# First layer's expert router in a two-layer hybrid backbone: four tiles routed one at a time, and the first pass's row products of three tiles moved ahead of the last tile's routing

## Chip, cores and metric

One Trainium2 chip, one core. The metric is the device time of one execution in microseconds (us). All data are float32.

## What is computed

Two layers over 256 context and 256 latent tokens of width 1024. Layer 0 mixes the tokens with a bidirectional state-space scan, layer 1 with differential attention. After each mixer comes a grouped mixture of 16 experts. The change touches the first layer's mixture alone, which runs over all 512 tokens. Cut to what matters:

```python
def grouped_moe(h, router_w, router_b, w_gate, w_up, w_down):
    scores = sigmoid(h @ router_w)                 # (512, 16)
    biased = scores + router_b
    grp = biased.reshape(t, 4, 4)
    grp_score = sum(top_k(grp, 2))                 # best group, then two experts inside it
    masked = where(best group, grp, -inf)
    idx = top_k(masked, 2)
    combine = scores at idx, normalised to sum 1
    for e in range(16):
        u = silu(h @ w_gate[e]) * (h @ w_up[e])
        out += combine[:, e] * (u @ w_down[e])
```

with h = modulate(rmsnorm(x + gate * mixer output), shift, scale).

## The kernel before

The 512 tokens are four tiles of 128, one token per partition. The program is written by hand as one instruction stream for each engine, with semaphores between them; the order in each stream is the order of execution.

**Last projection of the first mixer.** `wout_tensor` makes eight products, number n for tile t = n mod 4 and half n // 4 of the 1024 columns; each is 16 matmuls of 512 columns (`wout_part`, L1279), and the trace counts each such matmul as two rows. `wout_vector` adds each to the residual `X` (L1347, L1349). Tile t of `X` is finished with product 4 + t.

**Norm.** For a finished tile, ScalarE sums the squares (`square`, L548), GpSimd makes the reciprocal root (L572, L573), VectorE makes the modulated rows in two steps (`tile_mid`, L591, and `tile_out`, L599), which ScalarE stores to `moe_h_d` for later gathers (`store_rows`). TensorE transposes the unscaled tile (`Norm.tensor`, L614), and ScalarE and VectorE copy the halves out (`evict`, L566).

**Router.** Logits come from the transposed tile in two products: `logits_quarters` (L1646) and, after a copy by ScalarE (L1653), `logits_part` (L1659, the pick). `route_vector` then picks the two experts of each token on VectorE: a shift (L1712), ScalarE's sigmoid (L1690), and some twenty small instructions from L1719 to L1747. It runs for three parts: tile 0, tiles 1 and 2 together, tile 3. The masks M of which token chose which expert are ready when the last part ends.

**Placement.** `router_tensor` counts on TensorE each token's rank in its expert (L1668 to L1670). `place_vector` makes from ranks the 0/1 mask of the first group of tokens (`mask0`, signal FIRST), the table of groups (signal AB), and the order of the experts (PERM). `tokens_product` (L2068) then makes the first group's 128 tokens, transposed, as 8 x 4 matmuls of 128 columns (8 column blocks, 4 tiles, rows of the tile against its mask). `index_tensor` (L1678, 8 matmuls) gives the token numbers of the other nine groups; VectorE casts them (L1813, signal IDX), and `place_rest` runs to the signal WEIGHTS (L1850). GpSimd gathers the rows of the other groups from `moe_h_d` by those numbers, the first two gathers on IDX, the others as buffers come free.

**Experts.** Ten groups of 128 tokens; each has a gate product, an up product and a down product (L1962), 16 passes of 512 columns each, of which every expert takes the partitions of its tokens. The 48 weight matrices (2 MB each) come in a fixed sequence, numbered here from 0, through SyncE's queue (`sync_first`, `sync_rest`, L162) into ten buffers. Numbers 3 and 4 wait for the first half of the last projection product (`wo_mm` 8), 5 and 6 for its end, 7 for the last pick, 8 for the first group's row products and for all four stores of rows, 9 for WEIGHTS, and the others for a buffer's last product.

After the tenth group, GpSimd gathers the experts' rows back (L2481), VectorE weighs and adds them (L2516, L2522), and TensorE adds the last group's rows.

`keep_busy` (L313) issues matmuls of the identity that nobody reads.

## Time and profile before

| what | value |
|---|---|
| median of 3 runs | 1264.57 us (1264.36 to 1264.97) |
| the profiled execution | 1264.94 us |
| its span, first to last instruction | 1263.2 us |
| TensorE busy | 1215.7 us, 96% of the span |
| VectorE busy | 598.3 us, 47% |
| ScalarE busy | 376.9 us, 30% |
| GpSimd busy | 239.8 us, 19% |
| mean granted TensorE clock | 0.995 of full |
| DMA traffic | 348.00 MB, 275 GB/s over the span |

Busy time is an average over stages with different limits, and the fillers of `keep_busy` count as busy TensorE. The first layer's experts lie between about 559 and 790 us of the span, the stretch that the change touches between about 512 and 568 us. The engines are named PE (TensorE), PEld (its weight loads), DVE (VectorE), ACT (ScalarE), POOL (GpSimd) and SPq (SyncE's DMA queue) in the rows.

### The profile page before, as it was taken

The page shows a single profiled execution, that of the slowest core. Times are in us where ns is not written, and L with a number is a line of the kernel's source. Part 1 is how long each engine was busy: PE and PEld are TensorE (multiplying, and loading weights), DVE is VectorE, ACT ScalarE, POOL GpSimd, SP SyncE. Part 2 cuts the span into 40 slices and gives each one's busy share as a digit, 9 for nine tenths or more (in the row PEclk, how much of TensorE's full clock was granted, in tenths as well). Part 3 has the DMA queues.
Part 4 walks back from the last instruction along what each step waited for, and adds up shares of the span by engine and source line. Part 5 has one row for each costly group of instructions (what it writes and reads, how often), then busy time and mean ns, then how long its engine had stood idle before and what let it go on. Part 6 is the DMA issues. An engine that isn't in the chain of part 4 may idle for free. (4 is left out here: it accounts for less than half of the span.)

```text
span 1263.2 us, 15224 instructions
## 1 busy us (share of the span) xinstructions
PE 1215.7 (96%) x6051; PEld 577.2 (46%) x6051; DVE 598.3 (47%) x924; ACT 376.9 (30%) x714; POOL 239.8 (19%) x192
## 2 busy tenths in 40 slices
PE   5999999999999999989999999899999899999997
PEld 3444454554555444563433332444445555444423
DVE  2458477676876323561111121856767665232223
ACT  3335667666778000220100100410116521000000
POOL 1002356546556300000000002110200300000000
PEclk8999999999999999999999999999999999999999
DMA  9544544555317973389999999976148346999997
GB/s 303 185 138 150 198 146 156 202 203 196 117 56 268 343 262 149 143 357 425 426 428 426 429 427 416 392 282 232 68 174 366 122 185 247 426 426 426 426 423 274
DMA packets 87312, 348.00 MB, mean 275 GB/s; under 512 B 9697, under 2 KB 40849, under 8 KB 70465
## 3 DMA queue, kind: packets, MB, share of 16 engines
q1 hardware_dynamic: 81984, 328.92, 66.9%
q10 hardware_dynamic: 2743, 9.11, 1.8%
q0 software_dynamic: 2512, 8.97, 1.8%
q8 instruction: 49, 0.80, 0.3%
q14 instruction: 24, 0.20, 0.0%
HBM read 337.81 MB, written 9.17 MB: 275 GB/s over the span
## 5 line engine op out<-in xcount | busy, mean ns | idle before, releaser
L1962 PE MATMUL psum<-ring,arena 128*32 128x512 f32 (+2 forms) x1280 | 311.9, 596 | 1.6 <-DVE arena L2293 1.6
L911 PE MATMUL psum<-hT,ring 128*128 128x512 f32 x384 | 172.5, 600 | 1.7 <-ACT hT L460 1.7
L1962 PEld LDWEIGHTS psum<-ring,arena 128*32 128x32 f32 (+2 forms) x1280 | 95.3, 126 | 157.7 <-issue 153.3
L2899 PE MATMUL psum<-ring,hT 128*128 128x512 f32 x320 | 139.4, 593 | 1.0 <-ACT hT L2657 1.0
L1279 PE MATMUL psum<-ring 128*128 128x512 f32 x256 | 112.8, 596 | 0.6 <-issue 0.6
L923 PE MATMUL psum<-hT,ring 128*128 128x512 f32 x256 | 112.5, 592 | 0.0
L911 PEld LDWEIGHTS psum<-hT,ring 128*128 128x128 f32 x384 | 70.7, 190 | 86.4 <-issue 84.7
L2899 PEld LDWEIGHTS psum<-ring,hT 128*128 128x128 f32 x320 | 59.9, 190 | 74.1 <-issue 72.5
L1135 DVE SCALAR_TENSOR_TENSOR arena<-arena,X 128x512 f32<-128x512 f32 x96 | 87.9, 916 | 3.4
L1962 PE MATMUL psum<-arena 128*64 128x512 f32 (+1 forms) x256 | 88.4, 594 | 0.0
L1962 PE MATMUL psum<-spare,arena 128*64 128x512 f32 (+1 forms) x192 | 84.8, 594 | 0.0
L2229 ACT ACTIVATE arena<-psum 128x512 f32<-128x512 f32 x17 | 18.2, 1068 | 204.1 <-PE psum L1962 204.1
L1073 ACT ACTIVATE ring<-ring,dts 128x128 f32<-128x128 f32 x256 | 76.5, 387 | 0.5
L1279 PEld LDWEIGHTS psum<-ring 128*128 128x128 f32 x256 | 47.7, 190 | 59.3 <-issue 58.1
L923 PEld LDWEIGHTS psum<-hT,ring 128*128 128x128 f32 x256 | 47.4, 190 | 53.6 <-issue 53.6
L2278 DVE TENSOR_TENSOR arena<-arena,psum 128x512 f32<-128x512 f32 x17 | 18.1, 1064 | 107.6 <-PE psum L1962 107.6
L1231 POOL TENSOR_TENSOR arena<-arena 128x512 f32<-128x512 f32 x15 | 43.3, 2889 | 81.2 <-DVE arena L1182 81.2
L1962 PE MATMUL psum<-hT,arena 128*32 128x512 f32 (+2 forms) x160 | 56.4, 593 | 0.4 <-DMA hT<-in_moe_w_gate 0.4
L2988 ACT ACTIVATE arena<-psum 128x512 f32<-128x512 f32 x20 | 11.9, 597 | 114.3 <-PE psum L2899 114.3
L1221 POOL TENSOR_TENSOR arena<-arena,dts 128x512 f32<-128x512 f32 x32 | 37.6, 1196 | 32.7 <-ACT arena L1055 32.7
L1212 POOL TENSOR_TENSOR ring<-ring,arena 128x512 f32<-128x512 f32 x16 | 20.3, 1271 | 116.3 <-ACT ring L1066 113.2
L548 ACT ACTIVATE arena<-X 128x1024 f32<-128x1024 f32 x10 | 10.6, 1059 | 100.9 <-DVE X L1349 82.1
(388 smaller groups left out, 1694.2 us busy)
## 6 DMA issues: line engine op xcount, KB each, us to landing
ring<-in_moe_w_up SPq DMA_DIRECT2D x20, 2048.0 KB, 16.9
ring<-in_moe_w_down SPq DMA_DIRECT2D x19, 2048.0 KB, 21.1
ring<-in_moe_w_gate SPq DMA_DIRECT2D x18, 2048.0 KB, 13.2
ring<-in_ssd_w_in SPq DMA_DIRECT2D x18, 1024.0 KB, 8.0
ring<-acs_d SPq DMA_DIRECT2D x16, 1024.0 KB, 4.8
spare<-in_ada_w SPq DMA_DIRECT2D x16, 1024.0 KB, 5.0
arena<-in_ada_w SPq DMA_DIRECT2D x27, 512.0 KB, 5.6
ring<-in_da_w_in SPq DMA_DIRECT2D x6, 2048.0 KB, 18.0
```

Source lines behind the costliest of these rows:

```text
L911: mm = pe.matmul(psum[:, bank, :], w_[:, k, c0:c0 + P], hT[:, k, :], start=(k == 0), stop=(k == KD - 1))
L923: mm = pe.matmul(psum[:, 1, :], zw[b % 2][:, k, (i % 2) * P:(i % 2 + 1) * P], hT[:, k, :], start=(k == 0), stop=(k == KD - 1))
L1073: m = act.activation(x_, x_, ACT.Relu, scale=-1.0, bias=ebias[:, b:b + 1])
L1135: ins = v.scalar_tensor_tensor(out=o, in0=u_[:, :, tap:tap + SEG], scalar=cols[:, t_:t_ + 1], in1=o, op0=ALU.mult, op1=ALU.add)
L1212: pool.tensor_tensor(out=ec[:, 0:2], in0=ec[:, 0:2], in1=c4[:, 0:2].broadcast_to([P, 2, 2, P]), op=ALU.mult).then_inc(ec_ready, 1)
L1221: pool.tensor_tensor(out=XW[:, :, n, :].rearrange("p c (h e) -> p c h e", h=2), in0=xtok[:, i % 2].rearrange("p c (h e) -> p c h e", h=2), ...
L1231: step(pool.tensor_tensor(out=ysq, in0=z_, in1=z_, op=ALU.mult))
L1279: mm = pe.matmul(psum[:, wout_bank(n), :], yT[:, k, t * P:(t + 1) * P], slot((4 + k // KD, k // KD)[half], KD)[:, k % KD, :], start=(k == ...
L1962: mm = pe.matmul(psum[rows, dst, :], lhsT[:, k, rows], weight(s_, a, k, part), start=(k == 0), stop=(k == a - 1))
L2229: act.activation(by_down(u[:, n % 2, :]), as_made(psum[:, 2, :]), ACT.Silu).then_inc(s["silu"], 1)
L2278: v.tensor_tensor(out=by_down(u[:, j, :]), in0=by_down(u[:, j, :]), in1=as_made(psum[:, 3, :]), op=ALU.mult).then_inc(s["u_ready"], 1)
L2899: mm = pe.matmul(psum[:, 4 + m_ % 2, :], hT[:, k, t * P:(t + 1) * P], slot(qkv_slot[n], KD)[:, k, :], start=(at_k == 0), stop=(at_k == KD ...
```

## The change

The router's parts become the four tiles. `EARLY` work is made for tiles 0 to 2 while the last tile is normalised and routed: their ranks (`rank_early`), their masks (`early_mask`), and the row products of the first group (`tokens_early`), 24 of the 32, which accumulate in two PSUM banks that `open_banks` has begun with a product against zeros. When the last tile is routed, its rank, its mask and its 8 products remain. The rows of the last tile move from VectorE to GpSimd (`pool_tile`, three instructions in place of two). `index_tensor` goes behind the first group's gate product, the second group's transposes behind its up product, and four fillers stand in place of ten behind the ranks.

```diff
@@ class Norm
+            def pool_tile(self, pool, step, n):
+                t = self.tiles[n]
+                c = (0 if t < 2 else 1) - self.conds[0]
+                by_k = "p (q k) -> p q k"
+                pool.wait_ge(self.s["h_ready"], self.at["h_ready"] + n)
+                step(pool.tensor_tensor(out=self.mid, in0=self.src[:, t, :], in1=self.A[:, c, :], op=ALU.mult))
+                step(pool.tensor_scalar(self.mid, self.mid, rstd[:, t:t + 1], None, ALU.mult))
+                pool.tensor_tensor(out=self.rows[n].rearrange("p (k q) -> p q k", k=KD), in0=self.mid.rearrange(by_k, k=KD),
+                                   in1=self.S[:, c, :].rearrange(by_k, k=KD), op=ALU.add).then_inc(self.s["h_ready"], 1)
@@ wout_tensor
                 else:
-                    wout_part(pe, n, 0, 4)
+                    wout_part(pe, n, 0, 1)
+                    moe0.logits_quarters(pe, 1)
+                    wout_part(pe, n, 1, 4)
+                    moe0.logits_part(pe, 1)
                     moe0.norm.tensor(pe, (2,))
                     wout_part(pe, n, 4, KD).then_inc(wo_mm, 1)
-                    wout_part(pe, n, KD, KD + 2)
-                    moe0.logits_quarters(pe, 1)
-                    wout_part(pe, n, KD + 2, KD + 3)
-                    moe0.logits_part(pe, 1)
+                    wout_part(pe, n, KD, KD + 1)
+                    moe0.logits_quarters(pe, 2)
+                    wout_part(pe, n, KD + 1, KD + 3)
+                    moe0.logits_part(pe, 2)
...
             pe.wait_ge(wo_added, 7)
-            keep_busy(pe, 4, 6)
+            moe0.rank_early(pe)
+            moe0.open_banks(pe)
             moe0.norm.tensor(pe, (3,))
             keep_busy(pe, 4, 3)
-            moe0.logits_quarters(pe, 2)
-            keep_busy(pe, 4, 2)
-            moe0.logits_part(pe, 2)
-            keep_busy(pe, 4, 18)
+            moe0.logits_quarters(pe, 3)
+            moe0.tokens_early(pe, 0, 0, 4)
+            moe0.logits_part(pe, 3)
+            moe0.tokens_early(pe, 0, 4, KD)
+            for t in range(1, TT - 1):
+                moe0.tokens_early(pe, t, 0, KD)
@@ wout_vector
-                if half:
+                if half and t < TT - 1:
                     moe0.norm.tile_mid(v, step, t)
-                    if t < TT - 1:
-                        moe0.norm.tile_out(v, t)
-                    else:
-                        moe0.norm.evict(v, t, 1)
-                if n in (5, 6):
-                    moe0.route_vector(v, step, n - 5)
-            moe0.norm.tile_out(v, TT - 1)
-            moe0.route_vector(v, step, 2)
+                    moe0.norm.tile_out(v, t)
+                if half and t == TT - 1:
+                    v.wait_ge(wo_added, 2 * TT)
+                    moe0.early_mask(v, step)
+                    moe0.norm.evict(v, t, 1)
+                for p in {5: (0,), 6: (1, 2)}.get(n, ()):
+                    moe0.route_vector(v, step, p)
+            moe0.route_vector(v, step, TT - 1)
@@ class Moe
-                self.mask0 = carve(arena, 8704, nt, P)
+                self.mask0 = carve(arena, 8704 if self.masked else 12288, nt, P)
-                self.parts = ((0, 1), (1, 3), (3, 4)) if nt == 4 else ((0, 1), (1, 2))
+                self.parts = tuple((n, n + 1) for n in range(nt))
+                self.early = nt - 1 if nt == TT else 0
@@ router_tensor
-                pe.matmul(psum[:, 6, 0:nt * NE], self.strict, self.m.rearrange(flat), start=True, stop=False)
-                pe.matmul(psum[:, 6, 0:nt * NE], ones, self.pre.rearrange(flat), start=False, stop=True)
+                self.rank_products(pe, self.early, nt)
                 pe.matmul(psum[:, 6, 128:128 + NE], ones, self.t16[:, 0, :], start=True, stop=True).then_inc(s["rank_mm"], 1)
-                keep_busy(pe, 5, 10)
+                keep_busy(pe, 5, 4 if self.early else 10)
+
+            def rank_early(self, pe):
+                pe.wait_ge(*self.routed("M_EARLY"))
+                self.rank_products(pe, 0, self.early).then_inc(self.s["rank_mm"], 1)
+
+            def tokens_early(self, pe, n, k0, k1):
+                pe.wait_ge(*self.routed("EARLY"))
+                for k in range(k0, k1):
+                    pe.matmul(psum[:, k // 4, (k % 4) * P:(k % 4 + 1) * P], self.norm.rows[n][:, k * P:(k + 1) * P], self.mask0[:, n, :],
+                              start=False, stop=False)
+
+            def open_banks(self, pe):
+                for bank in range(2):
+                    pe.matmul(psum[:, bank, :], self.strict, self.pre[:, 0, 0:1].broadcast_to([P, NB]), start=True, stop=False)
@@ place_vector, before the groups' table is multiplied out
+                if self.early:
+                    v.wait_ge(self.norm.s["h_ready"], self.norm.at["h_ready"] + self.nt)
...
+            def early_mask(self, v, step):
+                v.wait_ge(self.s["rank_mm"], self.at["rank_mm"] + 1)
+                self.first_mask(v, step, 0, self.early)
@@ tokens_product
+                if self.early:
+                    pe.wait_ge(self.norm.s["h_ready"], self.norm.at["h_ready"] + self.nt)
                 for k in range(KD):
-                    for t in range(self.nt):
+                    for t in range(0 if n else self.early, self.nt):
@@ tensor
                 self.tokens_in(pe, 0, 0)
-                if not self.masked:
+                self.gate_or_up(pe, 0, 0, 0)
+                if self.masked:
+                    self.tokens_in(pe, 1, 1)
+                    self.gate_or_up(pe, 0, 0, 1)
+                else:
                     self.index_tensor(pe)
-                self.gate_or_up(pe, 0, 0, 0)
-                self.tokens_in(pe, 1, 1)
-                self.gate_or_up(pe, 0, 0, 1)
+                    self.gate_or_up(pe, 0, 0, 1)
+                    self.tokens_in(pe, 1, 1)
@@ gpsimd
             moe0.norm.pool(pool, step)
+            moe0.norm.pool_tile(pool, step, TT - 1)
             moe0.router_pool(pool)
```

`first_mask` is the five instructions that made `mask0` in `place_vector`, now for a range of tiles. ScalarE's copies of logits and its sigmoids follow the four parts in the same order. The second layer's router keeps its instructions.

TensorE between the last projection product and the first group's index products. Before (L313 fillers, L614 transposes, L1646 and L1659 logits, L1668 to L1670 ranks, L2068 row products, L1678 index):

```order
L614 MATMUL psum<-ident,X 128x128 x8
L313 MATMUL psum<-ident 128x128 x3
L1646 MATMUL psum<-hT,arena 32x128 x8
L313 MATMUL psum<-ident 128x128 x2
L1659 MATMUL psum<-arena 128x16
L313 MATMUL psum<-ident 128x128 x18
L1668 MATMUL psum<-arena 128x64
L1669 MATMUL psum<-arena,small 128x64
L1670 MATMUL psum<-arena,small 128x16
L313 MATMUL psum<-ident 128x128 x10
L2068 MATMUL psum<-arena 128x128 x32
L1678 MATMUL psum<-arena 128x10 x8
```

Now, with the changed file's line numbers (L1686 and L1687 ranks, L1704 the opened banks, L620 transposes, L1659 and L1672 logits, L1698 early row products, L1680 counts):

```order
L1686 MATMUL psum<-arena 128x48
L1687 MATMUL psum<-arena,small 128x48
L1704 MATMUL psum<-arena 128x512 x2
L620 MATMUL psum<-ident,X 128x128 x8
L313 MATMUL psum<-ident 128x128 x3
L1659 MATMUL psum<-hT,arena 32x128 x8
L1698 MATMUL psum<-arena 128x128 x4
L1672 MATMUL psum<-arena 128x16
L1698 MATMUL psum<-arena 128x128 x20
L1686 MATMUL psum<-arena 128x16
L1687 MATMUL psum<-arena,small 128x16
L1680 MATMUL psum<-arena,small 128x16
```

The fillers gave way to row products; 4 fillers, the last 8 row products and the gate product follow, and only then the index products.

VectorE from the last addition to the last tile's routing. Before:

```order
L1347 SCALAR_TENSOR_TENSOR arena<-psum,small,arena 128x512 [waits wo_added,wo_mm,dve_step]
L1349 TENSOR_TENSOR X<-X,arena 128x512 [waits dve_step]
L591 TENSOR_TENSOR arena<-X,arena 128x1024 [waits wo_added]
L566 COPY hT<-psum 128x4x128 [waits norm_h_T,dve_step]
L599 SCALAR_TENSOR_TENSOR arena<-arena,small 128x128x8 [waits norm_rst]
L1712 SCALAR_TENSOR_TENSOR arena<-psum,small,arena 128x16 [waits norm_rst,moe_logits_mm,norm_h_ready]
L1719 TENSOR_TENSOR arena<-arena 128x16 [waits moe_sig]
```

Now (L1857 to L1861 make the early mask, L1745 is the shift):

```order
L1359 SCALAR_TENSOR_TENSOR arena<-psum,small,arena 128x512 [waits wo_added,wo_mm,moe_route_done]
L1361 TENSOR_TENSOR X<-X,arena 128x512 [waits dve_step]
L1857 SCALAR_TENSOR_TENSOR arena<-psum,arena 128x6 [waits moe_rank_mm,wo_added]
L1858 TENSOR_TENSOR arena<-psum,arena 128x6 [waits dve_step]
L1859 SCALAR_TENSOR_TENSOR arena<-arena 128x6 [waits dve_step]
L1861 TENSOR_TENSOR arena<-arena 128x384 [waits dve_step]
L566 COPY hT<-psum 128x4x128 [waits norm_h_T]
L1745 SCALAR_TENSOR_TENSOR arena<-psum,small,arena 128x16 [waits norm_rst,moe_logits_mm]
L1752 TENSOR_TENSOR arena<-arena 128x16 [waits moe_sig]
```

The two instructions on 1024 columns left this engine, four for the early mask came.

GpSimd behind the last tile's reciprocal root, now:

```order
L572 TENSOR_SCALAR small<-small 128x1 [waits norm_sumsq]
L573 TENSOR_TENSOR small<-small 128x1 [waits pool_step]
L581 TENSOR_TENSOR arena<-X,arena 128x1024 [waits norm_h_ready]
L582 TENSOR_SCALAR arena<-arena,small 128x1024 [waits pool_step]
L583 TENSOR_TENSOR arena<-arena 128x128x8 [waits pool_step]
L1939 DMA arena<-moe_h_d,arena 128x1024 [waits moe_route_done,moe_rows_stored1,moe_rows_stored0]
```

The three instructions of 1024 columns stand between the root and the first gather.

## Rows read from the trace of the kernel before

**Rows 1.** Timeline of TensorE's weight loads, 779 to 792 us; in brackets idle time before, and releaser.
```profile
781.73 0.30 PEld L1962 LDWEIGHTS psum<-ring,arena 128*64 128x64 f32 x4 [1.70 <-DMA ring<-in_moe_w_down]
```

**Rows 2.** Stretches: length, busy us (PE, PEld, DVE, ACT, POOL), clock, DMA share, GB/s.
```profile
528.00:554.00 26.00, 22.54 (x190) 18.00 (x189) 19.01 (x72) 2.85 (x7) 0.73 (x2) 1.00 1.01 411
554.00:556.00 2.00, 2.00 (x20) 2.00 (x20) 1.75 (x8) 0.60 (x1) 0.00 (x0) 1.00 0.45 180
556.00:558.00 2.00, 2.00 (x21) 2.00 (x20) 1.91 (x4) 0.00 (x0) 0.00 (x0) 1.00 0.00 0
558.00:560.00 2.00, 2.00 (x19) 1.79 (x19) 0.90 (x4) 1.88 (x2) 0.00 (x0) 1.00 0.70 131
560.00:568.00 8.00, 7.63 (x40) 2.87 (x36) 2.67 (x15) 1.25 (x2) 2.06 (x2) 1.00 0.95 394
568.00:776.00 208.00, 207.22 (x1094) 76.44 (x1094) 31.66 (x45) 20.03 (x28) 6.55 (x7) 1.00 1.01 427
780.00:783.50 3.50, 3.42 (x8) 0.58 (x9) 1.00 (x5) 0.00 (x0) 1.99 (x3) 0.51 1.02 399
```

**Rows 3.** Timeline of SyncE's DMA issues: weight matrices 4, 8 and 9.
```profile
527.45 0.43 SPq L162 DMA_DIRECT2D ring<-in_moe_w_gate  x1
...
558.09 0.33 SPq L162 DMA_DIRECT2D arena<-in_moe_w_down  x1
563.32 0.36 SPq L162 DMA_DIRECT2D arena<-in_moe_w_gate  x1
```

**Rows 4.** Timeline of VectorE: last tile's routing (shift to end), and the cast of IDX.
```profile
543.12 0.23 DVE L1712 SCALAR_TENSOR_TENSOR arena<-psum,small,arena 128x16 f32<-128x16 f32 x1
543.63 0.17 DVE L1719 TENSOR_TENSOR arena<-arena 128x16 f32<-128x16 f32 x1 [0.28 <-ACT arena L1690]
...
544.04 0.17 DVE L1724 TENSOR_TENSOR arena<-arena 128x8 f32<-128x8 f32 x1
...
547.46 0.17 DVE L1747 TENSOR_TENSOR arena<-arena 128x16 f32<-128x16 f32 x1
...
559.73 0.17 DVE L1813 CAST arena<-psum 128x9 int32<-128x9 f32 x1 [1.04 <-PE psum L1678]
```

**Rows 5.** Timeline of TensorE, from the last projection to the first gate product.
```profile
531.03 4.54 PE L1279 MATMUL psum<-ring 128*128 128x512 f32 x10
...
538.98 1.09 PE L614 MATMUL psum<-ident,X 128*128 128x128 f32 x8 [2.07 <-DVE X L1349]
...
540.97 0.64 PE L1646 MATMUL psum<-hT,arena 128*32 128x128 f32 x16 [0.22 <-DVE hT L566]
...
550.69 7.31 PE L2068 MATMUL psum<-arena 128*128 128x128 f32 x64
557.84 1.85 PE L1678 MATMUL psum<-arena 128*128 128x10 f32 x16
559.62 0.64 PE L1962 MATMUL psum<-spare,arena 128*64 128x512 f32 x1
```

**Rows 6.** Timeline of GpSimd: last tile's reciprocal root, and the first gather.
```profile
540.47 0.54 POOL L573 TENSOR_TENSOR small<-small 128x1 f32<-128x1 f32 x1
...
560.80 1.10 POOL L1887 DMA_INDIRECT arena<-moe_h_d,arena  x1 [19.78 <-DVE arena L1813]
```

**Rows 7.** Timelines of GpSimd and VectorE around 315 us, in the scan.
```profile
314.01 2.54 POOL L1214 TENSOR_TENSOR ring<-ring,arena 128x1024 f32<-128x1024 f32 x1
...
314.82 2.01 DVE L1169 TENSOR_TENSOR X<-X,arena 128x256 f32<-128x256 f32 x1
```

**Rows 8.** Durations (min/median/max ns) of that VectorE line, of that GpSimd line, and a GpSimd group.
```profile
L1169 DVE TENSOR_TENSOR X<-X,arena x32: 424/510/2356, 135.8 to 420.8; 128x256 f32<-128x256 f32 x32
...
L1214 POOL TENSOR_TENSOR ring<-ring,arena x16: 2351/2360/2816, 110.5 to 403.2; 128x1024 f32<-128x1024 f32 x16
...
L1627 POOL CAST arena<-arena 128x256 f32<-128x256 int32 x1 | 0.4, 413 | 0.0
```

**Rows 9.** Timeline of VectorE behind the tenth group: the gathered rows' first weighing.
```profile
790.61 0.75 DVE L2516 TENSOR_SCALAR hT<-hT,arena 128x1024 f32<-128x1024 f32 x1 [9.50 <-DMA hT<-moe_y_d,arena]
```

More of the change, by code:

```diff
@@ L1744, in route_vector @@
                 for n in range(n0, min(n1, nt - 1)):
-                    step(tt(out=self.pre[:, n + 1, :], in0=self.pre[:, n, :], in1=self.m[:, n, :], op=ALU.add))
+                    ins = tt(out=self.pre[:, n + 1, :], in0=self.pre[:, n, :], in1=self.m[:, n, :], op=ALU.add)
+                    if n + 1 == self.early:
+                        ins.then_inc(s["route_done"], 1)
+                        v.wait_ge(*self.routed("M_EARLY"))
+                    else:
+                        step(ins)
                 if n1 == nt:
@@ L1767, in over_k @@
                     return x_.rearrange("p (o t) e -> p o t e", o=1).broadcast_to([P, 2, nt, NE])
[L1769 to L1774 removed]
+                self.first_mask(v, step, self.early, nt)
                 step(stt(out=self.key, in0=counts, scalar=float(NE), in1=self.tab[:, 0, :], op0=ALU.mult, op1=ALU.add))
@@ L3251, in _ @@
             moe0.norm.store_rows(act, 1)
+            moe0.logits_out(act, 1)
             moe0.norm.square(act, 2)
```

49 lines of the change are left out of this document (27 added, 22 removed).

## The prediction

> **What bounds the kernel now.** Read first what the end of the first layer's experts waited for. The last down product found its second weight matrix missing and stood 1.70 us until the transfer landed [rows 1]. Then the stretches [rows 2]: from 568 to 776 us the transfers run at 427 GB/s with a share of 1.01 while TensorE is busy 207.2 of 208 us. Both are full, but the one that waits at the end is TensorE. So a microsecond that TensorE saves at the front is not a microsecond saved: the weights still arrive at the rate of the queue, and what counts is when that queue is empty. It is empty once, just where the change works: share 0.45 in 554 to 556 us, 0.00 in the next two, 0.70 in the next two, 0.95 from 560 to 568 [rows 2]. That is 1.1 + 2.0 + 0.6 + 0.4 = 4.1 us of lost transfer. The reason stands in SyncE's issues [rows 3]: matrix 8 goes out at 558.09, behind the row products, and matrix 9 at 563.32, behind the signal WEIGHTS. Everything that the change can give passes through these 4.1 us.
>
> **The change, part by part.** All against the profiled execution.
>
> 1. *Start of the stream.* In the last projection product, tile 1's quarters and pick now stand ahead of the half that releases matrices 3 and 4 (number 4 at 527.45, [rows 3]). Quarters of one tile take 0.64 us [rows 5]; the pick, two short passes at the 0.12 us of an index pass (16 in 1.85, [rows 5]), 0.25. From there to 554 us the share is 1.01 [rows 2], so the stream up to matrix 7 ends 0.9 us later.
>
> 2. *The last addition.* Tiles 1 and 2 were routed in one go; now each takes what the last tile took, from the shift at 543.12 to the end of the masks at 547.63, 4.51 us [rows 4]. Tile 2's pick stands five matmuls before the end of the projection, and five take 4.54 us [rows 5]; the projection ends near 535.7, as before plus the shuffling, so tile 2 is routed from about 531.4 to 535.95. The two additions then end at about 537.5. Before, the transposes waited 2.07 us for them until 538.98 [rows 5]. That is 1.45 us won.
>
> 3. *To the last tile's shift.* TensorE first makes the early ranks (0.6) and opens two banks with 512 columns each (two of the five matmuls above: 1.75). The transposes start at 538.4, so 0.6 us of the 1.45 are left. Transposes, copies and quarters take it to 540.9; four early products of 0.23 each (7.31 for 32, [rows 5]) and the pick follow, and the shift comes at about 542.1, one microsecond earlier than 543.12. VectorE's early masks (some 1.2 us) lie beside the transposes, and the two long instructions that left VectorE stood right in front of the shift; this is where the rows' move helps.
>
> 4. *The rows on GpSimd, and what they do to VectorE.* The reciprocal root ended at 541.01 [rows 6] and moves with the addition to 539.55. Three instructions of 128x1024 follow. For two inputs the nearest row is 2.36 us [rows 8]; for the one with a scalar I take four times the cast of 256 columns, 1.65, with 2.36 as its upper bound; the third writes with a stride, 2.4 to 4.0, and I take 2.4. They collide with routing. At 314.01 a GpSimd instruction of that size ran 2.54 us; a VectorE instruction with two operands in SBUF, 0.42 at its fastest, started at 314.82 and lasted 2.01 us, to just behind the other's end [rows 7, 8]. So routing, nearly all of it such small instructions, runs one instruction in each gap. L1719 is ready at 542.6, inside the second GpSimd instruction (542.0 to 543.7), and runs at its end; then the third goes to 546.3, and L1723 behind it. The rest, from L1724 on, takes 3.59 us [rows 4]. The masks M are ready at 546.6 + 3.6 = 550.15, not 547.63: **2.5 us later**. Bounds: 546.6 if nothing blocks, 552.5 with the upper prices.
>    That the middle instruction, with one SBUF input, holds VectorE's reads like the others is not in the rows; without it M comes 1.65 earlier. The Trainium skill ("SBUF — State Buffer", Who interferes with whom) says that a VectorE instruction with two SBUF inputs contends with any GpSimd instruction that reads SBUF, the later one waiting it out; by that the 550.15 stands. For two inputs each the trace agrees, 2.01 us in place of 0.42 [rows 7, 8].
>
> 5. *From M to the gate.* Before, 12.0 us: 3.06 for ranks, masks and ten fillers, 7.31 for 32 row products, then a copy under the index products; the gate at 559.62 [rows 5]. Now about 2.0 (six fillers of 0.23 fewer, a mask of one tile), and 8 products, 1.83; the copies of the second half lie beside the gate's first passes. Gate at M + 4.0 = 554.1, **5.5 us earlier**. 20 of the 24 early products (4.6 us) lie beside routing and cost nothing.
>
> 6. *What is late next.* The index products stand behind the gate product: 16 passes of 512 columns, 7.0 us by five matmuls (ten passes) in 4.54, plus 1.85. The cast of IDX comes at M + 12.9 = 563.0, not 559.73 [rows 4]; **3.3 us later**. With it go the first gather, 560.80 to 564.1 [rows 6], and, 3.6 behind the cast as before, WEIGHTS and matrix 9, 563.32 to 566.6 [rows 3]. Queued behind matrix 9 on SyncE are all others.
>
> 7. *The queue.* The stream ends at 555.8 (step 1). Matrix 8 waits for the row products (554.0) and for the last rows' store, which GpSimd releases near 546.4 and which ends with the stream; it moves from 556.5 to 561.4 (2.1 MB at 427 GB/s). Then the queue is empty until the first gather's rows, about 565.1, and half empty until matrix 9: idle 0.7 + 3.7 + 0.3 = 4.7 us in place of 4.1. With the late start the stream is 0.9 + 0.6 = **1.5 us later**, and so is the last down product.
>
> 8. *Behind it.* VectorE starts on gathered rows at 790.61 [rows 9], which does not hang on the last matrix; TensorE's part meets it a few instructions later. Between none and all of the 1.5 hides there; I take half, 0.8. Sum: +0.7 us on 1264.94, 1265.6; the median stands 0.37 below the profiled execution: **1265.3**. The 5.5 us of step 5 vanish because TensorE reaches matrix 9 sooner and waits for it.
>
> **Rivals.**
> *VectorE is not held* (masks at 546.6). Then the cast comes at 559.5, the gathers fill the queue behind matrix 8, and of the 4.7 us idle only 0.7 stay: 0.9 + 0.7 - 4.1 = -2.5, 1262.1; up to 1 less if rows are also gathered back sooner. For it: routing has instructions with fewer operands, and only two of three GpSimd instructions must fit the rows. Against: the 2.01 us of [rows 7]. 0.25.
> *TensorE is the bound after all* and keeps the 5.5 us: 1259.1. Against it stands the 1.70 us wait [rows 1]. 0.06.
> *TensorE's clock, slower.* Between the last early product (546.6) and M TensorE has nothing, 3.5 us by the forecast; no filler is left there. The longest wait here that cost no clock is 2.07 us [rows 5]; after shorter waits and the 1.70, the granted clock was 0.51, so the lower level of 1.2 GHz, for 3.5 us [rows 1, 2]. It decides when M is past 551 and ranks, row products and half the gate run at half speed: the gate at 557, the cast at 566, the first gathered rows at 568. Matrix 8 then waits until 557.4, the queue is idle 7.5 us, and the stream 0.9 + 7.5 - 4.1 = 4.3 later; 0.8 hides: 1268.1. 0.13. The same fall with M at 550 costs about 1.2 and stays in the forecast.
> *The change does not do what it says*: openings, early ranks and the later pick eat step 3, so that the shift stays at 543.1. One microsecond more than the forecast, 1266.3, and in its range.
>
> **How the numbers follow.** Forecast 0.56, its own range 1263.5 to 1267.2 (masks 549 to 551.5, the clock either way); the others as given. 0.2% of this time, 2.5 us, is about what a measurement of this kernel can tell from no change: under 1262.05 is faster, over 1267.1 slower. Faster is TensorE's case and somewhat over half of the first rival's, 0.21; slower the clock's case and the edge of the forecast, 0.15; the rest, 0.64, is within. The range of 1261.6 to 1267.3 leaves out TensorE's case, the low edge of the first rival, and most of the clock's.
>
> **What would show it.** The gate product 5 to 6 us earlier in the span; L1752 and L1756 (the old L1719 and L1723) lasting about one and 2.5 us; L581 to L583 at 2.4, 1.65 and 2.4; the cast of IDX and matrix 9 later by about 3; an empty queue between matrix 8 and the first gather; and a weight load waiting for matrix 9 before the second group's gate. Wrong would be: routing of the last tile in 4.5 us, a queue without a hole, or a last down product that finds its weights.

## The result and the profile after

The changed kernel takes 1268.55 us (median of 6 runs, 1267.5 to 1271.56) against 1264.69 us of the kernel before on the same chip: ratio 1.0028, 95% interval 1.0018 to 1.0037. It is 0.28% slower, more than the 0.2% that can be told here. The forecast was 1265.3, its range ended at 1267.3.

The profiled execution took 1267.5 us, the fastest of the six, span 1265.8. It was 1.17 us ahead of the one before long before the change begins (an addition of the last projection starts at 458.82, not 459.99 us), by chance of the start. Its times are read below with 1.17 added where they stand against the old ones.

TensorE of the changed kernel, from the early row products (L1698) to the second group; a line in brackets ends an idle time:

```profile
540.83 4.71 PE L1698 MATMUL psum<-arena 128*128 128x128 f32 x40
548.07 0.40 PE L1686 MATMUL psum<-arena 128*128 128x16 f32 x2 [2.53 <-DVE arena L1785]
...
549.87 3.68 PE L2122 MATMUL psum<-arena 128*128 128x128 f32 x16
553.49 0.64 PE L2014 MATMUL psum<-spare,arena 128*64 128x512 f32 x1
...
560.50 1.95 PE L1711 MATMUL psum<-arena 128*128 128x10 f32 x16
...
569.41 1.09 PE L2088 MATMUL psum<-ident,arena 128*128 128x128 f32 x8
570.79 1.06 PE L2014 MATMUL psum<-ring,arena 128*32 128x512 f32 x6 [0.30 <-issue]
576.72 1.06 PE L2014 MATMUL psum<-arena 128*32 128x512 f32 x1 [4.86 <-DMA arena<-in_moe_w_gate]
...
585.67 0.66 PE L2025 MATMUL psum<-ident,arena 128*128 128x128 f32 x4
```

The gate product starts at 553.49 instead of 559.62 [rows 5], the index products come behind it, and then there is a new wait: 4.86 us for matrix 9. Two groups took twice their time: the 8 row products 3.68 us (1.83 by the old ones, [rows 5]) and the passes from 576.72 on, 1.06 us each instead of 0.59. The stretches, columns as in [rows 2], say why:

```profile
528.00:554.00 26.00, 22.99 (x150) 16.88 (x140) 18.11 (x70) 3.74 (x9) 8.29 (x5) 0.93 0.97 409
549.87:553.49 3.62, 3.62 (x18) 3.40 (x17) 3.35 (x9) 0.60 (x1) 0.00 (x0) 0.53 1.05 441
554.00:556.00 2.00, 2.00 (x12) 0.69 (x10) 1.73 (x9) 1.47 (x2) 0.00 (x0) 1.00 0.26 105
556.00:558.00 2.00, 2.00 (x12) 0.72 (x10) 1.93 (x4) 0.00 (x0) 0.00 (x0) 1.00 0.63 115
558.00:560.00 2.00, 2.00 (x12) 0.57 (x8) 0.62 (x2) 0.00 (x0) 0.00 (x0) 1.00 0.76 287
560.00:568.00 8.00, 8.00 (x46) 3.78 (x44) 2.92 (x17) 1.05 (x1) 2.07 (x2) 1.00 0.67 248
570.00:576.50 6.50, 1.56 (x11) 0.44 (x9) 1.65 (x2) 0.60 (x1) 0.94 (x1) 0.80 0.98 391
576.50:580.00 3.50, 3.28 (x16) 0.79 (x20) 0.00 (x0) 0.00 (x0) 0.00 (x0) 0.50 1.01 426
```

The granted clock is 0.50, the level of 1.2 GHz, behind the wait, and 0.53 over the row products. The queue is never quite empty now, but half empty for longer: 1.5 + 0.7 + 0.5 + 2.6 = 5.3 us lost from 554 to 568, against 4.1 [rows 2].

Timelines of SyncE (issues of matrices 8 and 9) and GpSimd (first gather), which answer to [rows 3, 6]:

```profile
556.40 0.33 SPq L162 DMA_DIRECT2D arena<-in_moe_w_down  x1
566.08 0.36 SPq L162 DMA_DIRECT2D arena<-in_moe_w_gate  x1
...
563.56 1.11 POOL L1939 DMA_INDIRECT arena<-moe_h_d,arena  x1 [17.32 <-DVE arena L1848]
```

And, of SyncE's waits from 525 to 585 us, the one for that store (total, count, longest):

```profile
SPq L1949 <- DMA moe_h_d<-arena: 15.0, 1, 15.0
```

Matrix 8 was held by the store of the last rows, not by the row products, which ended near 553.5. Timelines of VectorE and GpSimd while the last tile is routed [rows 4]:

```profile
541.53 0.55 DVE L1752 TENSOR_TENSOR arena<-arena 128x16 f32<-128x16 f32 x1 [0.28 <-ACT arena L1723]
542.12 0.17 DVE L1756 TENSOR_TENSOR arena<-arena 128x8 f32<-128x8 f32 x1
...
544.00 2.27 DVE L1767 TENSOR_SCALAR arena<-arena 128x4 f32<-128x4 f32 x1
...
540.94 2.86 POOL L582 TENSOR_SCALAR arena<-arena,small 128x1024 f32<-128x1024 f32 x1
543.88 2.37 POOL L583 TENSOR_TENSOR arena<-arena 128x1024 f32<-128x1024 f32 x1
```

One instruction of VectorE, L1767, was held for the length of GpSimd's third. Another, L1752, took 0.38 us longer than the old L1719 [rows 4] beside GpSimd's second, as it did in all eight traces with the rows on GpSimd; those behind it took 0.17. With the 2.10 of L1767 that makes the 2.5 us by which the routing, from the shift to the masks M, is longer than before. TensorE's timeline at the end of the tenth group, where [rows 1] stood:

```profile
781.96 0.66 PE L2025 MATMUL psum<-ident,arena 128*128 128x128 f32 x4 [0.94 <-DVE arena L2335]
783.40 7.09 PE L2014 MATMUL psum<-ring,arena 128*64 128x512 f32 x32 [0.78 <-DVE arena L2350]
...
795.78 3.65 PE L2264 MATMUL psum<-hT,ident 128*128 128x512 f32 x4 [2.55 <-DVE hT L2579]
```

The last down product finds its weights; the gathered rows come later instead (VectorE's first weighing at 793.65, not 790.61), and TensorE waits 2.55 us for them, again with half clock behind. The same three steps in the timeline of the kernel before:

```profile
778.40 0.66 PE L1973 MATMUL psum<-ident,arena 128*128 128x128 f32 x4 [0.94 <-DVE arena L2278]
779.84 9.81 PE L1962 MATMUL psum<-ring,arena 128*64 128x512 f32 x32 [0.78 <-DVE arena L2293]
...
792.74 1.98 PE L2207 MATMUL psum<-hT,ident 128*128 128x512 f32 x4 [0.35 <-DVE hT L2522]
```

So TensorE is 3.56 us late at the tenth group; at the first group's transposes it was 585.67 against 582.12, 3.55. It lost all of it ahead of 585 us and nothing from there to the tenth group, and with the 1.17 it is 4.7.

### The profile page after: what moved, and what is told of

Same layout as the page of the kernel before. It is cut to its first block, busy times and chain, and to the rows that moved or that the text cites. A ratio compares the mean times of both kernels' runs of the same rounds, so it can differ in the third digit from the quotient of the medians.

```text
span 1265.8 us, 15136 instructions
## 1 busy us (share of the span) xinstructions
PE 1214.0 (96%) x5995; PEld 574.3 (45%) x5995; DVE 601.5 (48%) x940; ACT 377.1 (30%) x716; POOL 247.4 (20%) x195
## 4 chain that ended last, share of the span: by engine, by line
PE 81%; DVE 7%; DMA 5%; SPq 3%; ACT 2%; issue 1%; POOL 0%; DVEq 0%; ACTq 0%
PE psum L2014 24%; PE psum L917 10%; PE psum L2956 10%; PE psum L929 9%; PE psum L1285 8%; PE psum L2122 2%; DMA spare<-in_moe_w_down 2%; PE psum L3015 2%; PE psum L962 2%; PE psum L982 2%; PE psum L2179 2%; SPq L1986 1%; PE psum L978 1%; PE psum L357 1%; SPq L291 1%
## 5 line engine op out<-in xcount | busy, mean ns | idle before, releaser
L3045 ACT ACTIVATE arena<-psum 128x512 f32<-128x512 f32 x20 | 11.9, 597 | 114.3 <-PE psum L2956 114.3
L2014 PEld LDWEIGHTS psum<-arena 128*64 128x64 f32 (+1 forms) x256 | 25.5, 126 | 43.7 <-issue 37.8
```

The source lines that it names most:

```text
L2014: mm = pe.matmul(psum[rows, dst, :], lhsT[:, k, rows], weight(s_, a, k, part), start=(k == 0), stop=(k == a - 1))
```

## The experiments

Four theories: **A**, the index products behind the gate make matrix 9 late; **B**, the rows on GpSimd, which hold VectorE and store late; **C**, the clock, which falls twice; **D**, the queue's empty time, which would show at the last matrix. The position of each trace is read against SyncE's issue of matrix 3 in the same trace (527.08 before, 526.86 in the changed kernel), since the traces start up to 1.8 us apart. That issue itself comes 0.95 us later in the changed kernel and in all runs made from it, that is all but e5; against the kernel before, or e5, 0.95 has to be added to their columns. All columns but the last two are a row's start minus that: the first gate pass, the issue of matrix 9, TensorE's first pass on matrix 9, the first and the tenth group's transposes of `u`; then the median, and the ratio to the kernel before on the same chip.

| kernel | gate | 9 out | 9 used | group 1 | group 10 | us | ratio (95%) |
|---|---|---|---|---|---|---|---|
| before | 32.54 | 36.24 | 48.05 | 55.04 | 251.32 | 1264.69 | 1 |
| changed | 26.63 | 39.22 | 49.86 | 58.81 | 255.10 | 1268.55 | 1.0028 (1.0018 to 1.0037) |
| e1 | 24.99 | 35.17 | 49.55 | 57.27 | 253.55 | 1266.02 | 1.0007 (0.9999 to 1.0016) |
| e2 | 26.38 | 36.39 | 46.41 | 53.40 | 251.12 | 1266.67 | 1.0021 (1.0010 to 1.0032) |
| e3 | 23.01 | 35.61 | 46.28 | 55.35 | 251.63 | 1266.34 | 1.0010 (1.0001 to 1.0018) |
| e4 | 26.67 | 39.27 | 53.46 | 60.44 | 256.73 | 1268.30 | 1.0030 (1.0019 to 1.0041) |
| e5 | 30.86 | 43.46 | 53.63 | 62.73 | 259.02 | 1272.14 | 1.0061 (1.0048 to 1.0074) |
| e6 | 25.02 | 37.62 | 48.06 | 55.04 | 253.52 | 1264.95 | 1.0004 (0.9995 to 1.0012) |
| e7 | 23.07 | 34.34 | 45.11 | 52.10 | 249.24 | 1264.65 | 0.9995 (0.9987 to 1.0004) |
| e8 | 23.05 | 30.88 | 45.13 | 53.58 | 249.86 | 1262.29 | 0.9982 (0.9971 to 0.9992) |
| e9 | 25.01 | 37.61 | 48.27 | 58.06 | 254.34 | 1269.12 | 1.0036 (1.0022 to 1.0049) |
| e10 | 25.00 | 37.59 | 48.36 | 55.34 | 252.43 | 1268.20 | 1.0021 (1.0011 to 1.0031) |
| e11 | 23.03 | 30.85 | 45.69 | 53.48 | 249.76 | 1263.57 | 0.9987 (0.9978 to 0.9996) |
| e12 | 25.00 | 32.81 | 46.46 | 53.44 | 249.72 | 1264.68 | 0.9993 (0.9984 to 1.0002) |

The kernel before had medians of 1264.82 us on the chip of e1 to e4, 1264.87 on that of e5 to e8 and 1265.65 on that of e9 to e12, so kernels of different chips compare best by the ratio. The columns show one execution each: e2's is its fastest (1263.69 us), e8's its second slowest (1266.12).

**The one number to see:** group 10 minus group 1 is 196.28 or 196.29 us in ten of the fourteen traces, the first two included. In these TensorE alone sets the length of the stage; what it loses ahead of the first group's transposes it still has at the tenth's. Only e2, e6, e7 and e10 show 0.8 to 2.2 us more, all of it between the start and the end of the tenth group's up product: a matrix came late there.

### e1: WEIGHTS ahead of the index wait

```diff
 if not self.masked:
+    self.place_rest(v, step)
     v.wait_ge(s["rank_mm"], at["rank_mm"] + 3)
     v.tensor_copy(self.idx[:, 1:G], ...)
-    self.place_rest(v, step)
```

> The changed kernel, with VectorE's last placement step (to the signal WEIGHTS) put ahead of its wait for the index products instead of behind it; the cast of IDX is then the last. VectorE has nothing from 558.65 to 562.50 us there, so WEIGHTS should come at about 561.9 and matrix 9 go out at 562.1 instead of 566.08; IDX and the first gather stay within 0.2 us. Theory A (the late matrix 9 is the cost: TensorE waits 4.86 us for it at 576.72 and then runs 4.6 us at half clock): the wait falls to under 1.5 us, the second group's gate starts at 572.5 or earlier, and the time falls by 3.5 to 5 us, to 1263.5 to 1265. Rival B (the rows on GpSimd, which make the masks late by 2.5 us and hold matrix 8 back by their store, are the cost): nothing of that is touched, 1268 to 1268.6. Rival C (the clock at the row products and behind the wait, 1.85 and 1.95 us): only the second fall can go, 1266.5. Rival D (the empty queue, 5.4 us, is the cost and shows at the end of the stage as a late last matrix): about 2 us less of it, 1266.5, with a wait for the last down matrix.

Matrix 9 went out 4.05 us earlier, the median fell by 2.5 us. The wait did not go, it changed its object, as the timelines of TensorE, SyncE and GpSimd show:

```profile
576.15 1.97 PE L2087 MATMUL psum<-ident,arena 128*128 128x128 f32 x8 [6.64 <-DMA arena<-moe_h_d,arena]
...
563.70 0.36 SPq L162 DMA_DIRECT2D arena<-in_moe_w_gate  x1
564.15 0.81 SPq L162 DMA_DIRECT2D spare<-in_moe_w_up  x1
565.74 0.34 SPq L162 DMA_DIRECT2D ring<-in_moe_w_gate  x1
...
564.48 1.11 POOL L1938 DMA_INDIRECT arena<-moe_h_d,arena  x1 [16.57 <-DVE arena L1849]
```

The first gather's rows, issued among three matrices, took 11.7 us to 576.15; before, with only matrix 8 ahead, 6.3 (560.80 to 567.08). So A has to be widened: in the changed kernel IDX is late, rows and matrix 9 both hang on it, and with matrix 9 freed the rows are what TensorE waits for.

### e2: index products inside the gate product

```diff
@@ product, behind the passes of block k
+    if not self.masked and n == m == 0 and k == 4:
+        self.index_tensor(pe)
@@ tensor
-    self.index_tensor(pe)
```

> The changed kernel, with the eight index products inside the first group's gate product, behind five of its eight blocks (at about 557.8 us, when the groups' table AB is just ready), instead of behind it. The cast of IDX should come at 559.8 instead of 562.50, the first gather at 560.9, matrix 9 at 563.4 instead of 566.08; TensorE is at the second group's gate at the same 570.8. Theory A: the wait for matrix 9 falls from 4.86 to about 2.2 us or less, so the time by 2.7 us, to 1265.9, and by 1.9 more, to 1264, if the clock then holds. Rival B: unchanged, 1268 to 1268.6. Rival D (the queue): the gathers come earlier as well, the queue's empty time falls by about 2.5 us, 1266. Together with the run that only brings WEIGHTS forward it tells whether late gathers cost anything beside the late matrix: if not, that run is the faster of the two by about 1 us.

TensorE's timeline, row products and second group:

```profile
550.44 2.91 PE L2124 MATMUL psum<-arena 128*128 128x128 f32 x16
...
573.31 0.62 PE L2014 MATMUL psum<-arena 128*32 128x512 f32 x1 [1.67 <-DMA arena<-in_moe_w_gate]
```

In the profiled execution, 1263.69 us, the wait fell to 1.67, the clock held behind it, and group 1 was 5.4 us earlier than in the changed kernel; the row products, at 2.91 us, still had part of the first fall. But 12 executions lay between that, with a mean clock of 0.999, and 1271.16 with 0.991, and the three slowest have the three lowest clocks. The mechanism is as expected in this execution. The median is 1.9 us lower, but the intervals of the two kernels overlap, so a gain is not shown.

### e3: the last tile's rows on VectorE

```diff
-if half and t < TT - 1:
+if half:
     moe0.norm.tile_mid(v, step, t)
+    if t == TT - 1:
+        moe0.norm.evict(v, t, 1)
     moe0.norm.tile_out(v, t)
...
-moe0.norm.pool_tile(pool, step, TT - 1)
```

(The early mask stays ahead of these.)

> The changed kernel, with the last tile's rows made on VectorE in two steps as in the kernel before (the first step behind the early mask, the second behind the copy of the transposed half), and no instruction of 1024 columns on GpSimd. The index products stay behind the gate. VectorE is free from 539.06 to 541.02 us there, so the shift should come at 541.5 (0.5 later), the routing take 4.5 us instead of 7.0, and the masks M be ready at 546.0 instead of 548.02; the rows' store goes out at 541.5 instead of 546.28, so matrix 8 no longer waits for it and goes out at about 551.5 instead of 556.40. Theory A (late matrix 9 is the cost): everything up to WEIGHTS is 2 us earlier, but TensorE also comes 2 us earlier to its wait, which stays 4 to 5 us; the time falls by 2 us at most, 1266.5, and stays above the kernel before. Rival B (rows on GpSimd are the cost): at or under the kernel before, 1262 to 1264.7, with a wait for matrix 9 under 2 us. Rival D: the queue's empty time falls by 4 us, 1265.

Timelines of TensorE, VectorE and SyncE:

```profile
549.09 2.05 PE L2123 MATMUL psum<-arena 128*128 128x128 f32 x16
...
574.34 1.06 PE L2015 MATMUL psum<-arena 128*32 128x512 f32 x1 [4.90 <-DMA arena<-in_moe_w_gate]
...
545.32 0.17 DVE L1768 TENSOR_SCALAR arena<-arena 128x4 f32<-128x4 f32 x1
553.66 0.33 SPq L162 DMA_DIRECT2D arena<-in_moe_w_down  x1
```

The instruction that GpSimd held takes 0.17 us again, and TensorE no longer waits 2.5 us for M, and the row products keep the clock. Gate, matrix 8 and matrix 9 come 3.6 to 3.9 us earlier; the wait for matrix 9 is the same 4.90, as A said, with the half clock behind. The median gains 2.2 and stays above the kernel before: B is a part, not the cause.

### e4 and e6: fillers in the two waits

```diff
 for t in range(1, TT - 1):
     moe0.tokens_early(pe, t, 0, KD)
+keep_busy(pe, 4, 20)
...
 self.tokens_in(pe, 1, 1)
+keep_busy(pe, 5, 44)
```

> The changed kernel with 20 fillers (2.3 us) behind the early row products, in the 2.53 us in which TensorE waits for the masks M, and 44 fillers (5 us) ahead of the second group's gate product, where it waits 4.86 us for matrix 9. Nothing else moves. Rival C (the clock): the row products behind M run at the full clock, 1.83 us instead of 3.68, so gate, index, IDX and matrix 9 come 1.85 us earlier, and the second group starts at the full clock, 1.95 us saved: both add up to 3.8 us, 1264.7. Theory A (lateness of matrix 9 with its wait is most of the cost, the clock a part of it): the wait itself stays, 1.85 come through the earlier WEIGHTS and up to 1.95 by the clock, so 1264.7 to 1266.7 too; but if the clock only lengthens what a later wait hides anyway, 1268.5. If the row products run at half clock in spite of the fillers, the idle time ahead of M is not what lowers it.

TensorE's timeline in e4, the two sets of fillers:

```profile
545.81 4.63 PE L313 MATMUL psum<-ident 128*128 128x128 f32 x40
...
570.82 9.99 PE L313 MATMUL psum<-ident 128*128 128x128 f32 x88
```

Sized wrongly: a filler is two rows of 0.115 us, so 20 take 4.6 us and 44 take 10. The clock held, and the fillers cost what it gave back. In e6 they are 10 and 22:

> The changed kernel with fillers again, fitted this time: a filler took 0.23 us in the run with 20 and 44 of them, which were so 1.8 us and some 4 us too long. Now 10 ahead of M (2.3 us, the wait is 2.53) and 22 ahead of the second group's gate (5 us, the wait is 4.86). Rival C (the clock): row products at the full clock, 2.05 instead of 3.68 us, so gate, index, IDX and matrix 9 come 1.6 us earlier; the second group starts at the full clock, 1.95 us saved: 1265 to 1266, and a narrower spread than the changed kernel's 4 us, since an execution no longer falls to half clock by chance. Theory A: the same 1.6 through WEIGHTS, and most of the 1.95; so here A and C agree, and what is left over the kernel before (about 0.5 to 1 us) is the wait itself. No change at all, 1268 to 1268.6, would say that half clock costs nothing here.

The same timeline in e6:

```profile
551.04 2.05 PE L2123 MATMUL psum<-arena 128*128 128x128 f32 x16
...
569.87 5.08 PE L313 MATMUL psum<-ident 128*128 128x128 f32 x44
...
773.33 1.94 PE L2015 MATMUL psum<-ring,arena 128*64 128x512 f32 x8 [1.14 <-DMA ring<-in_moe_w_up]
```

The median falls by 3.6 us, to the kernel before (1.0004), though no wait became shorter: TensorE works on things that nobody reads, at the full clock, until M and matrix 9 are there. The table shows the sizes: gate and matrix 9 1.6 us earlier, group 1 3.77 earlier, which with the 0.95 is still that much behind the kernel before. Now the queue, which is still late, shows: 1.14 us of waiting for an up matrix of the tenth group. This execution is 3.2 us behind the kernel before at the tenth group and level with it at the end; 1.3 us of that come back at the last down product (8.5 us, not 9.81), the rest is not assigned.

### e9 and e10: each set of fillers alone

> The changed kernel with the 10 fillers ahead of M alone. Both sets of fillers together took 3.6 us off the changed kernel's median (1268.55 to 1264.95). If each fall of the clock costs what its own stretch shows, this one gives 1.6 us (row products 2.05 us instead of 3.68; gate, IDX and matrix 9 earlier by that) and the wait for matrix 9 stays at about 4.9 us with half clock behind it: 1266.9. If the first fall is hidden by the wait for matrix 9: 1268.3.

> The changed kernel with the 22 fillers ahead of the second group's gate alone. If each fall costs what its own stretch shows: 1.95 us less, 1266.6, row products still at 3.7 us, no wait shown for matrix 9 over 1 us and the full clock from the second group's first pass. If nearly all of the 3.6 us is this fall: 1265.

TensorE's timeline in e10:

```profile
549.37 0.40 PE L1686 MATMUL psum<-arena 128*128 128x16 f32 x2 [2.53 <-DVE arena L1785]
...
551.18 2.05 PE L2122 MATMUL psum<-arena 128*128 128x128 f32 x16
...
576.52 0.62 PE L2014 MATMUL psum<-arena 128*32 128x512 f32 x1 [0.44 <-DMA arena<-in_moe_w_gate]
```

Neither set alone gives a gain that can be told (1.0036 and 1.0021, with intervals that overlap the changed kernel's); the 3.6 us of both do not split into 1.6 and 1.95. Part of the reason stands in the first two lines: without fillers ahead of M, after the same 2.53 us of waiting, the row products of this execution ran at the full clock. The first fall is not certain, so e9 takes away something that is there in some executions alone. Behind e9's wait for matrix 9 (4.89 us) the half clock lasted longer than in the changed kernel, group 1 coming 9.79 us behind the first pass on matrix 9, not 8.95. How often each fall happens can't be read from one trace a kernel; that stays open.

### e5: the index products moved alone

```diff
@@ the kernel before, tensor
-    self.index_tensor(pe)
     self.gate_or_up(pe, 0, 0, 0)
-    self.tokens_in(pe, 1, 1)
+    self.index_tensor(pe)
     self.gate_or_up(pe, 0, 0, 1)
+    self.tokens_in(pe, 1, 1)
```

> The kernel before, with one part of the change alone: the index products behind the first group's gate product, the second group's transposes behind its up product. Router, rows and early work stay as they were. Theory A (the index behind the gate makes IDX, gathers, WEIGHTS and matrix 9 late, and TensorE waits for one of them ahead of the second group): the gate starts 1.7 us earlier, at 557.9 us, IDX comes at 566.8 instead of 559.73, matrix 9 goes out at 570.3 and lands at 580, while TensorE could be there at 575; 5 us of waiting and about 2 us of half clock behind it, less the 1.7 gained at the gate and what the kernel before loses at the last matrix (1.70 and the half clock behind it, 2.7): 1268 to 1271. Rival B (the rows on GpSimd are the cost of the change): within 0.2% of the kernel before. Rival D (the queue): matrix 9 is 7 us later, so the queue is empty for 4 to 5 us more and the last matrix late by that: 1269 to 1270, with a wait there.

Timelines of SyncE and TensorE:

```profile
569.27 0.36 SPq L162 DMA_DIRECT2D arena<-in_moe_w_gate  x1
...
579.44 1.06 PE L1962 MATMUL psum<-arena 128*32 128x512 f32 x1 [4.39 <-DMA arena<-in_moe_w_gate]
```

This is the sharpest run: the order of a few products, nothing of rows or early work, costs 7.3 us between the medians of its chip. The gate gains 1.7, matrix 9 goes out 7.2 later, TensorE waits 4.39 and then runs at half clock, and group 1 is 7.7 late. B would have had no change. By the ratios, 1.0061 and 1.0028, the rest of the change, with its early ranks, masks and row products, gains some 4 us.

### e7 and e8: rows on VectorE and index inside the gate, then matrix 9 freed

e7 is e2 and e3 together, the index behind six blocks. e8 adds:

```diff
+    self.chosen(v, step).then_inc(s["route_done"], 1)
     v.wait_ge(s["rank_mm"], at["rank_mm"] + 3)
...
-    sp.wait_ge(*self.routed("WEIGHTS"))
+    sp.wait_ge(*self.routed("CHOSEN"))
```

(`chosen` is the product and the sum over `prod`, the last users of matrix 9's buffer, taken out of `place_rest`.)

> The changed kernel with both reversals that each gained: the last tile's rows on VectorE, and the index products inside the first group's gate product (behind six of its eight blocks here, since with the earlier gate the table AB is ready only then). M as in the run with the rows on VectorE, 2 us earlier than in the changed kernel; IDX at about 557.5, 5 us earlier; first gather 558.6, matrix 9 at 560.9 instead of 566.08. TensorE is ready for the second group at 568. If lateness of rows and matrix 9 is the cost (theory A), the two gains add up to what the stage can give: wait of 0 to 3 us, second group at 568 to 571, and the time 1262 to 1264, under the kernel before, bounded by the last down matrix. If the gains do not add (rival D, the queue bounds the stage): 1265 to 1266.

> As the run with rows on VectorE and index products inside the gate, and matrix 9 freed earlier: of the step to WEIGHTS only the product and the sum that still use its buffer stand ahead of the wait for the index products, with a signal of their own, so matrix 9 goes out at about 557.6, just ahead of the first gather at 558.6. In the run that brought all of WEIGHTS forward, the first gather's rows took 11.6 us from issue, behind matrices 9 to 11, and TensorE waited 6.64 us for them. Theory A' (rows and matrix 9 compete, and the one issued last is what TensorE waits for): the gather lands 8 to 11 us after its issue, 567 to 570; TensorE waits 0 to 3 us for it instead of for matrix 9, and the time is within 1 us of the run without this step. If instead the queue's empty stretch counts, matrix 9 going out 3 us earlier gains up to 2 us at the last matrix: 1261 to 1263.

Timelines of TensorE, SyncE and GpSimd in e8:

```profile
557.08 1.95 PE L1712 MATMUL psum<-arena 128*128 128x10 f32 x16 [0.32 <-DVE arena L1842]
572.05 1.09 PE L2098 MATMUL psum<-ident,arena 128*128 128x128 f32 x8 [2.59 <-DMA arena<-moe_h_d,arena]
...
559.21 0.36 SPq L162 DMA_DIRECT2D arena<-in_moe_w_gate  x1
...
560.14 1.10 POOL L1947 DMA_INDIRECT arena<-moe_h_d,arena  x1 [19.22 <-DVE arena L1850]
```

e7 has group 1 at 52.10, with the 0.95 2.0 us earlier than the kernel before, and yet its time (0.9995): the tenth group's up product takes 0.86 us longer for a late matrix, as in e6, so the queue takes part of it back. D was right in part here, not for the changed kernel. e8 has matrix 9 3.5 earlier than e7, no late matrix behind, and 1262.29 us: **0.18% under the kernel before**, with 1 outside the interval, and 0.46% under the changed one by the two ratios. The gather lands 11.9 us behind its issue and TensorE waits 2.59 for it. e8's trace is of an execution of 1266.12 us with a mean clock of 0.992, in which the clock fell behind the index products and behind this wait; its group 1, 1.5 later than e7's, does not stand for the median.

### e11 and e12: fillers for the clock as well, and the rows back on GpSimd

e11 is e8 with the index behind seven blocks and 11 fillers ahead of the second group's transposes; e12 has the rows on GpSimd, index behind six, 10 fillers ahead of M and 9 there.

> Everything that gained, together: rows of the last tile on VectorE, index products inside the first group's gate product (behind seven of eight blocks, so that TensorE doesn't wait for the table AB, which cost 0.32 us and was followed by half clock in the two runs with six), matrix 9 freed by its own signal, and 11 fillers (2.5 us) ahead of the second group's transposes, where TensorE waited 2.59 us for the gathered rows and then had half clock. Theory: the two falls of the clock that the run without fillers showed go (its executions lay at 1260.3 to 1262.7 with few falls and at 1263.8 to 1266.3 with more), so 1260 to 1261, under both kernels. If the queue bounds the stage by now (the last matrices late, as in the run whose executions had no early wait): 1262.3 as without fillers.

> The same, but with the last tile's rows on GpSimd as the change has them, and 10 fillers ahead of M for the wait that this makes; index products behind six blocks (the table AB comes 2 us later, but so does the gate), 9 fillers ahead of the second group's transposes. Theory B in its remainder: masks 2 us later, matrix 8 held by the late store of rows, 2 us later. If TensorE's start counts: 2 us slower than the run with the rows on VectorE, 1262 to 1263. If the queue bounds the stage, about 1 to 2 us as well, since matrix 8 goes out 2.5 us later. If neither, within 0.5 us of it, and the move to GpSimd cost nothing but its fall of the clock.

TensorE's timeline in e11:

```profile
571.88 1.92 PE L2098 MATMUL psum<-ident,arena 128*128 128x128 f32 x8 [2.15 <-DMA arena<-moe_h_d,arena]
```

A miss for e11: the index ran without a wait, but matrices 10 and 11 then went out 2 us earlier, at 560.25 and 561.37, around the first gather, whose rows came no sooner. The fillers ended 2.15 us too early, with half clock behind (1.92 us for the transposes, 1.09 in e8). It gains over the kernel before (0.9987), nothing over e8. e12 is 1.1 us slower than e11 by the medians of the same chip, 1 to 2 were expected, but the intervals overlap: once the rest is mended, a cost of the rows on GpSimd is not shown. In e12's trace the clock fell behind the index products, as in those of e7 and e8.

## Why the prediction was wrong

The steps up to the matrices held, on the old clock of times (the trace's plus 1.17):

- *Steps 1 to 3*: matrix 4 at 527.23 in the trace, so 0.95 later (0.9 forecast); the additions end at 537.6 (537.5); the shift comes at 542.2 (542.1).
- *Step 4*: the direction held, the instruction did not. Beside GpSimd's second instruction (2.86 us, over the upper bound of 2.36) the first of VectorE's five small instructions with two inputs in SBUF took 0.38 us longer, and the other four ran 0.17 us each; its third held one VectorE instruction with a single input for 2.27. M came at 549.2, not 550.15. By the rule of the Trainium skill ("SBUF — State Buffer", Who interferes with whom) a VectorE instruction with two SBUF inputs contends with a GpSimd instruction that reads SBUF; of the five beside the second instruction this trace shows it for one at most.
- *Steps 5 and 6*: gate at 554.7 (554.1), cast of IDX 563.7 (563.0), first gather 564.7 (564.1), matrix 9 at 567.2 (566.6). The gate is M + 5.5, not M + 4.0: the row products ran at half clock, which the forecast had left as an either-or of 1.2 us in its range.
- *Step 7*: matrix 8 at 557.6 (556.5), held by the store as said; 5.3 us of queue time lost (4.7).

**What failed is the end of step 7 and step 8**: the stream is "1.5 us later", "and so is the last down product", with half of it hidden. The lateness was given to the wrong engine, and with that the opening's "what counts is when that queue is empty" failed. Step 8 did have TensorE wait for matrix 9, but only as what eats the 5.5 us of step 5; that matrix 9 itself came 3.3 us later by step 6 was not carried on. TensorE's start of the second group should have been summed up: matrix 9 used at 577.9 on the old clock instead of 575.1, 2.75 late, and then 1.96 at half clock, which is 4.7 at the first group's transposes. That this fall follows a wait for a matrix stood in [rows 1, 2]: 1.70 us, then 0.51. The forecast had a rival for the clock, but only ahead of M, and put it past M = 551. Its 1268.1 lies close to the measured time by luck: M came at 549.2, and the queue lost 5.3 us, not the 7.5 of its sum. Then the 196.28 us: nothing between the first and the tenth group gives any of it back, since matrices beyond the first ten follow TensorE (they wait for the buffers that it frees). "A microsecond that TensorE saves at the front is not a microsecond saved" was half true, as e7 shows; one that it loses there was still lost at the tenth group.

At the end of the stage some came back: the 1.70 wait and its half clock, 9.81 us for the last down product against 7.09, did not recur, so it ended only 2.0 late, near the 1.5 of the forecast but not for its reason: it found its weights. But the gathers of the experts' rows, whose first weighing [rows 9] step 8 had left in place, hang on TensorE's products ahead of it and came 4 to 5 us later: 2.55 us of waiting instead of 0.35, and 1.7 us of half clock. That is 5.9, of which 0.8 is given back in a wait that the kernel before had next. Nothing was hidden, where the forecast hid half. The profiled execution ends 3.8 late (2.6 between the spans, and 1.17), the medians are 3.86 apart; the 1.3 us in between are not assigned: from the tenth group's transposes to the end the fourteen traces take 481.6 to 486.2 us.

So A is the cause, with C in its price: e5 shows both without the rest of the change, e6 that with both falls filled the change costs nothing that can be told, e3, e7 and e8 that mending the lateness gains. C makes up about 3.6 us when both falls go; what one fall costs alone stays open (e9, e10). B (2.2 us) works through the same lateness. D matters once TensorE is early.

## What to carry to other kernels

When work moves behind a long product, sum up when the engine that sets the stage's length reaches the next thing it needs, not only when the queue gets empty; here lateness there was kept to the tenth group, and the 4.86 us of waiting were followed by 1.96 us lost at half clock. Fillers sized to both waits brought the clock back (e6), but they need the wait's true length, which moves with every mend (e11). When two transfers are needed for one step, freeing the first of them early can make the other late (e1).

## What was not expected of the hardware

- After the same idle time of 2.52 to 2.53 us ahead of M the 8 row products took 3.68 us in the changed kernel, 2.91 in e2, and 2.05 in e1 and e10: the granted clock fell in some executions and not in others. The changed kernel's runs spread over 4 us, e2's over 7.5, with mean clocks of 0.991 to 0.999.
- In e7, e8 and e12 the clock fell behind the index products, whose matmuls have ten columns, with only 0.31 or 0.32 us of waiting ahead of them; a stretch of e7, columns as in [rows 2]:

```profile
560.00:562.00 2.00, 2.00 (x8) 0.57 (x6) 1.69 (x10) 0.00 (x0) 1.70 (x2) 0.50 0.67 223
```

The index products run from 556.78 to 558.7 there. In the other eleven traces they have no wait ahead of them, and the clock stays at 1.00.

- An indirect gather of 128 rows took 6.3 us from its issue with one matrix ahead of it (kernel before), and 11.6 to 11.9 us among three (e1, e8, e11).
